# A decoder layer's gated FFN: casts, taps and saves put in another order around a Strassen stage

**Profile.** One profiled execution on the slowest core, in us unless ns is written; L12 is line 12 of the kernel. 1 busy time (PEld: TensorE's weight loads), 2 busy tenths in 40 slices (PEclk: granted clock), 3 DMA queues, 4 the chain that ended last, 5 costly groups with the idle time before them and its releaser, 6 DMA issues.

```text
span 1898.3 us, 31732 instructions
## 1 busy us (share of the span) xinstructions
PE 1807.5 (95%) x11890; PEld 1730.1 (91%) x11890; DVE 1007.4 (53%) x1463; ACT 511.9 (27%) x716; POOL 761.1 (40%) x622
## 2 busy tenths in 40 slices
PE   5899999999999988999999999889999999999996
PEld 4889978788899977999999999889999999999996
DVE  5764244426533325222234379867666667666665
ACT  5210033413411113011121032444444444100002
POOL 2233310022223333433333323588888885333320
PEclk9999999999999989999999999999999999999998
DMA  4121130022222222223234331232222225422302
GB/s 128 46 54 38 47 91 23 12 68 62 62 75 68 68 73 76 74 62 88 73 83 105 120 96 45 68 90 79 67 86 70 78 67 204 147 91 90 109 0 91
DMA packets 167650, 146.09 MB, mean 77 GB/s; under 512 B 14598, under 2 KB 150507, under 8 KB 167526
## 3 DMA queue, kind: packets, MB, share of 16 engines
q1 hardware_dynamic: 163468, 130.73, 23.1%
q10 hardware_dynamic: 4092, 14.13, 2.0%
HBM read 111.59 MB, written 33.21 MB: 76 GB/s over the span
## 4 chain that ended last, share of the span: by engine, by line
PE 67%; POOL 13%; DVE 10%; issue 5%; ACT 2%; DMA 1%; POOLq 1%; ACTq 0%; SPq 0%; DVEq 0%
PE ps L2415 13%; PE ps L2421 12%; PE ps L2418 12%; PE ps L2852 5%; POOL w_lo L1196 3%; POOL w_hi L1196 2%; POOL slot L1196 2%; PE pt L2999 2%; PE pt L3001 2%; PE pt L3000 2%; PE ps L2999 2%; PE ps L2624 2%; POOL s_tmp L1226 2%; PE ps L3000 2%; PE ps L3001 2%
## 5 line engine op out<-in xcount | busy, mean ns | idle before, releaser
L2415 PE MATMUL ps<-h_hi,w_hi 128*128 128x352 f32 x1608 | 363.0, 334 | 11.3 <-POOL w_lo L1063 6.7
L1056 POOL TENSOR_TENSOR mark<-eps 128x1 f32<-128x1 f32 x123 | 38.3, 311 | 825.9 <-PE ps L2421 297.8
L2421 PE MATMUL ps<-h_hi,w_lo 128*128 128x352 f32 x1608 | 349.4, 325 | 0.0
L2418 PE MATMUL ps<-h_lo,w_hi 128*128 128x352 f32 x1608 | 349.3, 326 | 0.0
L2415 PEld LDWEIGHTS ps<-h_hi,w_hi 128*128 128x128 f32 x1608 | 270.2, 191 | 23.3 <-issue 12.3
L2421 PEld LDWEIGHTS ps<-h_hi,w_lo 128*128 128x128 f32 x1608 | 278.2, 190 | 0.0
L2418 PEld LDWEIGHTS ps<-h_lo,w_hi 128*128 128x128 f32 x1608 | 276.2, 190 | 0.0
L1063 POOL TENSOR_TENSOR w_lo<-w_raw,w_hi 128x1024 fp32r<-128x1024 f32 x69 | 179.2, 2597 | 5.5
L2220 DVE SCALAR_TENSOR_TENSOR cv<-ext,pv,cv 128x1072 f32<-128x1072 f32 x88 | 160.1, 1819 | 9.4 <-DVE fstate L2218 2.0
L2337 DVE TENSOR_TENSOR x_acc<-x_acc,pt 128x352 f32<-128x352 f32 x136 | 70.9, 521 | 50.0 <-PE pt L3001 47.2
L2337 DVE TENSOR_TENSOR x_acc<-x_acc,ps 128x352 f32<-128x352 f32 x128 | 66.7, 521 | 41.8 <-PE ps L3001 37.8
(11 more groups left out here) (435 smaller groups left out, 3941.8 us busy)
## 6 DMA issues: line engine op xcount, KB each, us to landing
w_raw<-in_w_in SPq DMA_DIRECT2D x52, 512.0 KB, 4.3
w_raw<-in_ffn_up SPq DMA_DIRECT2D x26, 512.0 KB, 4.5
act_in<-act_dram SPq DMA_DIRECT2D x11, 1056.0 KB, 5.0
act_dram<-cv SPq DMA_DIRECT2D x22, 512.0 KB, 2.7
y_all<-in_ffn_up SPq DMA_DIRECT2D x18, 512.0 KB, 4.6
gates_dram<-y_all ACTq DMA_DIRECT2D x16, 528.0 KB, 2.7
cst<-gates_dram SPq DMA_DIRECT2D x16, 528.0 KB, 3.6
w_raw<-in_ffn_down SPq DMA_DIRECT2D x12, 512.0 KB, 3.9
```

What stands on the lines that cost most here:

```text
L2415: mm(dst[:, c, 0:CH], f_hi[n][:, k, :], h_hi[:, k, tok], start=k == 0, stop=False)
L2418: mm(dst[:, c, 0:CH], f_hi[n][:, k, :], h_lo[:, k, tok], start=False, stop=False)
L2421: last = mm(dst[:, c, 0:CH], f_lo[n][:, k, :], h_hi[:, k, tok], start=False, stop=k == KD - 1)
```

**Starting point.**

| | us |
|---|---|
| median of 3 runs | 1902.24 (1900.17 to 1904.72) |
| profiled execution | 1900.17, span 1898.3 |
| PE busy | 1807.5 (95%) |
| DVE busy | 1007.4 (53%) |
| POOL busy | 761.1 (40%) |
| ACT busy | 511.9 (27%) |
| granted TensorE clock, mean | 0.984 |

**Reference program.**

```python
h2 = rmsnorm(x, w['norm2_g'])
up = h2 @ w['ffn_up']                        # 1024 -> 2 x 2816 columns
up_ext = jnp.concatenate([ffn_hist, up], axis=1)
g_ff, u_ff = jnp.split(causal_dwconv(up_ext, w['ffn_conv_w'], w['ffn_conv_b']), 2, axis=-1)
x = x + (jax.nn.silu(g_ff) * u_ff) @ w['ffn_down']
```

**Patch.** The buffer `e1`, which lay in `rstd`, moves to a part of `y_all`, so `left_save` no longer waits for the last plain block to be read. The casts of the first Strassen pair are all done by ScalarE before its `left_save`, and GpSimd waits for all seven right-hand operands before slot 3 of that pair. x1 is normalized in one piece, and sums, taps and block reads of the plain part are interleaved anew; the quarters are lowered in another order. In each later pair, the cast of slot 2 for the next pair stands behind the silu and `first_half_out` on ScalarE (it stood ahead of them), and on VectorE the Y read after the second product stands between the two later taps (it stood ahead of both), and the read after the fourth stands behind the gate product (it stood ahead of it). The tail of the stage is reordered to match.

```diff
--- before.py
+++ after.py
@@ -583,8 +583,7 @@
     slots += [x[:, :, :, :] for x in slot_y]
     pair_raw = [[w_raw[n][:, :, :] for n in range(2)],
                 [y_flat[:, 3072 + 1024 * n:4096 + 1024 * n].rearrange("p (k n) -> p k n", k=KD) for n in range(2)]]
-    e1 = rstd[:, 0:TH]
-    u2, u3 = (y_flat[:, 5120 + TH * n:5120 + TH * n + TH] for n in range(2))
+    e1, u2, u3 = (y_flat[:, 5120 + TH * n:5120 + TH * n + TH] for n in range(3))
 
     def by_bank(x):
         return x.rearrange("p (c n) -> p c n", c=2)
@@ -1198,10 +1197,8 @@
         def slot_unused(q, n):
 
             if isinstance(q[0], int) and pair_of(q) == 0:
-                if n == 3:
-                    gp.wait_ge(up_full, 2 * NPL)
-                else:
-                    gp.wait_ge(right_split, 7)
+                gp.wait_ge(up_full, 2 * NPL)
+                gp.wait_ge(right_split, 7)
             else:
                 gp.wait_ge(p_full, of(q, 7, n + 1 - 7))
 
@@ -1616,24 +1613,23 @@
         plain_tap(1, 1)
         gate_silu(1, 3)
         sum_upper(OP_T2)
+        plain_tap(2, 0)
         sum_upper(OP_T4)
-        plain_tap(2, 0)
         plain_tap(2, 1)
         gate_silu(2, 5)
+        plain_tap(3, 0)
+        gate_silu(3, 7)
         cast((0, 0), 0, 0)
         cast((0, 0), 0, 1)
-        plain_tap(3, 0)
-        for q in range(3):
+        for q in range(4):
             quarter_upper(q)
-        cast((0, 0), 0, 2)
-        quarter_upper(Q_T3)
+        for n in range(2, 7):
+            cast((0, 0), 0, n)
 
         def left_save(q):
 
             act.wait_ge(p_full, of(q, 7, 1))
-            if isinstance(q[0], int) and pair_of(q) == 0:
-                act.wait_ge(up_read, 2 * NPL)
-            else:
+            if not (isinstance(q[0], int) and pair_of(q) == 0):
                 act.wait_ge(u_read, of(q, 5, -1))
             od.run(sc.activation(by_bank(e1), ps[0][:, 0:2, 0:CC], ACT.Copy), x_read)
 
@@ -1649,25 +1645,20 @@
             first = isinstance(i, int) and pair_of(q) == 0
             e = pair_of(q, NPL)
             left_save(q)
-            if first:
-                cast(q, 0, 3)
-                gate_silu(NPL - 1, 2 * NPL - 1)
-                plain_tap(NPL - 1, 1)
-                for n in range(4, 7):
-                    cast(q, 0, n)
             if nxt is not None:
                 cast(nxt, (s + 1) % 2, 0)
-            if not first:
+            if first:
+                plain_tap(NPL - 1, 1)
+            else:
                 first_tap(pair_of(q, NPL - 1), 0, None, (u_read, of(q, 5, 0)),
                           of(q, 2, 2 * NPL - 3 if isinstance(i, int) and pair_of(q) == 1 else 2 * NPL - 2))
             if nxt is not None:
                 cast(nxt, (s + 1) % 2, 1)
-                cast(nxt, (s + 1) % 2, 2)
             if not first:
                 gate_silu(None, of(q, 2, 2 * NPL))
-            first_half_out(q, 2 * NPL - 1 if first else of(q, 2, 2 * NPL))
+            first_half_out(q, 2 * NPL if first else of(q, 2, 2 * NPL))
             if nxt is not None:
-                for n in range(3, 6):
+                for n in range(2, 6):
                     cast(nxt, (s + 1) % 2, n)
             else:
                 act_upper(0, 0)
@@ -2227,10 +2218,10 @@
             od.run(v.tensor_tensor(gate, gate, up, ALU.mult))
             od.run(v.tensor_tensor(act_n[:, :].rearrange("p (s n) -> p s n", s=NB), gate_new, up_new, ALU.mult), prod_done)
 
-        def normalize_x1(lo, hi):
+        def normalize_x1():
 
             dve.wait_ge(x1_sent, 16 * KD)
-            for k in range(lo, hi):
+            for k in range(KD):
                 od.run(v.scalar_tensor_tensor(x1[:, k, :], x1[:, k, :], pv[:, PV_G2 + k:PV_G2 + k + 1], rstd,
                                               ALU.mult, ALU.mult))
 
@@ -2248,37 +2239,34 @@
 
         dve.wait_ge(h2_split, KD)
         ffn_tokens(0, 0)
-        normalize_x1(0, 2)
+        normalize_x1()
+        later_tap(0, 0, 1)
         ffn_tokens(0, 1)
-        normalize_x1(2, 6)
-        later_tap(0, 0, 1)
+        od.run(v.tensor_tensor(raw_sum(OP_T1), x_part(0, 1), x_part(0, 0), ALU.subtract), t_added)
+        later_tap(0, 1, 2)
+        ffn_product(1)
+        od.run(v.tensor_tensor(x_part(0, 1), x_part(1, 1), x_part(0, 1), ALU.subtract), t_added)
         ffn_tokens(1, 0)
-        normalize_x1(6, KD)
-        later_tap(0, 1, 2)
-        od.run(v.tensor_tensor(raw_sum(OP_T1), x_part(0, 1), x_part(0, 0), ALU.subtract), t_added)
-        ffn_product(1)
-        ffn_tokens(1, 1)
-        od.run(v.tensor_tensor(x_part(0, 1), x_part(1, 1), x_part(0, 1), ALU.subtract), t_added)
         od.run(v.tensor_tensor(raw_sum(OP_T2), x_part(1, 1), raw_sum(OP_T1), ALU.subtract), t_added)
         later_tap(1, 0, 3)
         sum_lower(OP_T1)
-        ffn_tokens(2, 0)
+        ffn_tokens(1, 1)
         od.run(v.tensor_tensor(raw_sum(OP_T4), x_part(1, 0), raw_sum(OP_T2), ALU.subtract), t_added)
         later_tap(1, 1, 4)
         ffn_product(2)
         sum_lower(OP_T2)
-        ffn_tokens(2, 1)
+        ffn_tokens(2, 0)
         later_tap(2, 0, 5)
         sum_lower(OP_T4)
+        ffn_tokens(2, 1)
         later_tap(2, 1, 6)
         ffn_product(3)
         ffn_tokens(3, 0)
         later_tap(3, 0, 7)
-        quarter_lower(Q_B11)
-        quarter_lower(Q_B21)
+        for q in range(3):
+            quarter_lower(q)
         ffn_tokens(3, 1)
         quarter_lower(Q_T3)
-        quarter_lower(Q_B22)
 
         def part_out(q, n, dst, add):
 
@@ -2301,25 +2289,24 @@
             i, s = q
             first = isinstance(i, int) and pair_of(q) == 0
             e = pair_of(q, NPL)
-            if not first:
+            if first:
+                dve.wait_ge(x_read, 1)
+                part_out(q, 1, by_bank(u2), by_bank(e1))
+                later_tap(NPL - 1, 1, 2 * NPL)
+                ffn_product(NPL)
+            else:
                 second_half_out((i, s - 1), 6, 0, u2)
-            dve.wait_ge(x_read, of(q, 2, 1))
-            part_out(q, 1, by_bank(u2), by_bank(e1))
-            if first:
-                later_tap(NPL - 1, 1, 2 * NPL)
-            else:
-                later_tap(pair_of(q, NPL - 1), 0, of(q, 2, 2 * NPL))
+                later_tap(pair_of(q, NPL - 1), 0, of(q, 2, 2 * NPL), (1,))
+                dve.wait_ge(x_read, of(q, 2, 1))
+                part_out(q, 1, by_bank(u2), by_bank(e1))
+                later_tap(pair_of(q, NPL - 1), 0, None, (2,))
+                ffn_product(pair_of(q, NPL))
             part_out(q, 3, by_bank(u3), by_bank(e1))
-            if not first:
-                ffn_product(pair_of(q, NPL))
             if extra is not None:
                 extra()
             second_half_out(q, 4, 1, u3)
-            if first:
-                ffn_product(NPL)
             part_out(q, 5, by_bank(ext[1][:, FH:FH + TH]), by_bank(e1))
-            if extra is None:
-                later_tap(e, 1, of(q, 2, 2 * NPL + 1))
+            later_tap(e, 1, of(q, 2, 2 * NPL + 1))
 
         def act_lower(i, s):
 
@@ -2347,20 +2334,17 @@
         st_pair((NST // 2 - 1, 0))
         st_pair((NST // 2 - 1, 1), lambda: act_lower(0, 0))
         second_half_out((NST // 2 - 1, 1), 6, 0, u2)
-        later_tap(NFF - 1, 1, 2 * NFF - 1, (1,))
         dve.wait_ge(ld_x1[0], 16)
         dve.wait_ge(ld_x1[1], 16)
         ffn_sums(0, 0, down_sets(), 0, 2)
-        later_tap(NFF - 1, 1, None, (2,))
+        later_tap(NFF - 1, 0, 2 * NFF, (1,))
         ffn_sums(0, 0, down_sets(), 2, 4)
-        later_tap(NFF - 1, 0, 2 * NFF, (1,))
-        ffn_sums(0, 0, down_sets(), 4, 7)
         later_tap(NFF - 1, 0, None, (2,))
-        ffn_sums(0, 0, down_sets(), 7, 11)
+        ffn_sums(0, 0, down_sets(), 4, 8)
         ffn_product(NFF)
-        ffn_sums(0, 0, down_sets(), 11, 15)
+        ffn_sums(0, 0, down_sets(), 8, 12)
         act_lower(0, 1)
-        ffn_sums(0, 0, down_sets(), 15, 24)
+        ffn_sums(0, 0, down_sets(), 12, 24)
 
         def down_group(i, s):
 
@@ -2956,7 +2940,7 @@
                 pe.wait_ge(a_split, of(q, 7, n + 1))
                 if first:
                     if n in (0, 2, 3, 6):
-                        pe.wait_ge(right_split, {0: 4, 2: 5, 3: 6, 6: 7}[n])
+                        pe.wait_ge(right_split, {0: 4, 2: 5, 3: 7, 6: 6}[n])
                     else:
                         pe.wait_ge(right_split, {1: 2, 4: 1, 5: 3}[n])
                 if first and n < 2:
```

**After the run.** Slower: a run takes 2.7% more time than it did.

The changed kernel took 1953.33 us (median of 4 runs), the kernel before 1903.48 us beside it: ratio 1.0271, 95% interval 1.0225 to 1.0318. It is slower, as forecast, but by 50 us where 13 were forecast, and outside the range of 1902 to 1928 us.

What follows compares the result with a forecast made beforehand. The prediction took GpSimd to bound the loop, 21.0 us a pair becoming 22.0: 16 us lost over 16 pairs. With 3 us gained in the head and an even tail, 13 us slower: 1915 us, range 1902 to 1928.

Steps and rivals of the forecast that it cites:

- GpSimd as the pace of the loop: Loop: GpSimd's subtraction for slot 3 recurs every 21.0 us and sets the time of a pair.
- booked 0.8 us: Loop, VectorE: the PSUM read placed between the two taps adds 0.8 us on the way to the silu.
- The ring through cast 2: Loop: Z read, silu, late cast 2, remainder and next GpSimd subtraction close at 22.5 to 23.5 us, taken as 22.0.
- the taps speed up where GpSimd idles: Loop, VectorE: the second tap runs uncontended as GpSimd idles before cast 2, hence 22.0 us a pair.
- 3 us gained: Head of the Strassen stage: earlier first product and shorter second-pair wait, less a later third product, net 3 us gained.
- its own case for the other side: Faster taps close the loop in 21.0 us, only the head counts, 6 us gained: 1896 us; chance of faster 0.17.
- earlier sums and quarters start the first product 5 us sooner: Head: TensorE's 5.66 us idle before the first product shrinks, and that product starts about 5 us sooner.
- The forecast for the third product of the first pair: Head: seven casts before left_save, and slot 3 waiting for the last quarter, start this product some 4 us later.
- The 5.82 us wait of the second pair: Head: TensorE's wait for left_save behind the last cast mostly goes, as GpSimd runs earlier into pair 1.
- The forecast that the tail is even: End of the stage: the reordered tail neither gains nor loses time.
- The sign of the whole: Whole kernel: slower by 13 us, with chances slower 0.72, same 0.11, faster 0.17.
- the edit on which it rested: Loop, ScalarE: cast 2 behind silu and first_half_out, the main part of 1.0 us more in each of 16 pairs.

Runs made afterwards that it cites:

- GpSimd's earlier start on slot 3: Kernel with only the head changed, but GpSimd's slot 3 wait in the first pair as before the change: 1908.29 us, ratio 1.0017.

**Why the prediction was wrong.**

**The main cause of the outcome.** In the changed loop VectorE reads the Y banks only after it has waited for ScalarE's first tap and done one later tap. TensorE's fourth product needs that read, because it adds to the same banks, and so starts about 2.1 us late in each pair. With this one read moved, and all else as before the change, the kernel took 1951.61 us against 1902.92; the whole change took 1953.33 us. Putting it back in the changed kernel took 31.2 us off (1922.12 us).

**What bounds the loop.** The prediction had GpSimd as the pace of the loop, at 21.0 us a pair, and asked only how the change would lengthen the chain through GpSimd. It did not ask who waits for the read that the change moves. After the change TensorE's fourth product paces, by a ring of 22.9 us, a chain of waits that comes back to that product one pair later. A pair has a gate half and an up half; the ring is three products (9.1), cast 5 and the up half's first tap (3.1), its two later taps (5.0), the Z read (1.4), the gate half's first tap (1.8), one later tap (1.7), the Y read (0.8). This is the step that failed. GpSimd was the pace only in part even before the change: TensorE was busy for 331.4 of the loop's 333.1 us, the first pairs took 20.55 us with no wait on TensorE, and only later ones took 20.55 and 21.45 us in turn, which makes the 21.0. So any new wait of TensorE went into the time almost in full. That the ring really runs through the other half's taps was shown by leaving one of them out of the kernel with the read moved: 40.2 us came back (1951.61 to 1911.41), although that tap ends 7.6 us ahead of the read.

**The price of the moved read.** The prediction booked 0.8 us, about the length of the read (0.7), as an addition to the way from the Z read to the silu. The way to the read itself was not priced. Before the change, the read follows the Z read at once. VectorE's timeline of the kernel before:

```profile
1418.31 0.43 DVE L2294 TENSOR_TENSOR ext<-pt,y_all 128x264 f32<-128x264 f32 x1
...
1419.62 0.71 DVE L2286 TENSOR_TENSOR y_all<-ps,cst 128x528 f32<-128x528 f32 x1 [0.21 <-DVE ext L2296]
1421.45 0.17 DVE L2218 COPY fstate<-ext 128x18 f32 x1 [1.12 <-ACT cv L1570]
```

and TensorE's, where the fourth product starts:

```profile
1421.65 0.41 PE L2972 MATMUL ps<-hq_hi,w_lo 128*128 128x264 f32 x2
```

The read ends at 1420.33 and TensorE needs it at 1421.65: 1.3 us to spare. After the change it starts 4.9 us after the Z read began (1374.09 to 1379.00) instead of 1.3 us (1418.31 to 1419.62). 3.6 us later, with 1.3 to spare, leaves 2.3 us of waiting; 2.1 were measured. That the read would come too late could be seen in the trace of before: the first later tap cannot start ahead of the copy at 1421.45, and TensorE needs the read's end at 1421.65. That such a wait is then lost in every pair takes one step more, to see that the delay comes back through the sixth product, cast 5 and the up half's taps.

**The clock.** The prediction left TensorE's clock in the loop out. The stretch of the fourth product in two neighbouring pairs of the changed kernel (columns: stretch, length, busy time of each engine, granted clock, DMA):

```profile
1379.00:1384.00 5.00, 4.24 (x22) 4.24 (x23) 3.46 (x4) 2.35 (x3) 1.07 (x2) 0.66 0.00 0
1356.00:1361.00 5.00, 4.15 (x34) 4.15 (x35) 3.46 (x4) 2.35 (x3) 1.00 (x1) 1.00 0.00 0
```

After waits of much the same length the granted clock fell to a mean of 0.66 in one pair (a wait of 2.10 us) and stayed at 1.00, which is 2.4 GHz, in the other (2.17 us). In the pair with the fall two matmuls take 0.44 us from their start to the next for a part of the time, the 1.2 GHz level, and otherwise 0.24 to 0.25. Nine of the 16 pairs have such a fall; eight of them take about 24.4 us instead of 22.9, and the ninth, the last, 22.6, as TensorE waits only 0.30 us at its end. In these 16 pairs TensorE's busy time rose from 331.4 to 345.8 us for the same work, 14.4 us, and its idle time from 1.7 to 30.7 us, 29.0 us: together the loop's 43.4.

**The ring through cast 2.** The prediction's own mechanism was that GpSimd, with cast 2 behind the silu, waits for that cast and starts its next subtraction later, at 1.0 us a pair. It exists, and was sized too large and put first: worked out at 22.5 to 23.5 us and taken as 22.0, it turned in 21.3. With only cast 2 moved behind the silu, the pair went from 20.8 to 21.3 us and the kernel to 1911.56 us against 1902.92: 0.5 us a pair where 1.0 was forecast. GpSimd waited 21.9 us for the cast in 14 pairs. In the changed kernel this ring is hidden behind the longer one: the Y read alone costs 48.7 us, cast 2 alone 8.6, the head alone 6.5 (1909.42 us), together 63.8, and the whole change costs 50. The loops say so more directly: 23.6 us a pair with the read alone, 23.5 with the whole change.

One part of the reasoning held: the taps speed up where GpSimd idles. In the changed loop the tap beside an idle GpSimd takes 1.33 us (at 1379.85, GpSimd idle from 1379.91 to 1383.84), and one beside a working GpSimd 2.33 us (at 1369.09). The Trainium skill, page "GPSIMD Engine Reference", section "Specifications", says that GpSimd shares its SBUF interfaces with VectorE, with contention when VectorE reads two SBUF inputs; the trace agrees, with these two numbers.

**The head.** The prediction had 3 us gained (and 6 in its own case for the other side); with the head alone changed, the kernel lost 6.5 us (1909.42 against 1902.92), 8.3 us in the trace. The step that failed was that earlier sums and quarters start the first product 5 us sooner: it starts 5.7 us later (1220.92 against 1215.23). It needs the low part of the first quarter, which VectorE makes out of the high part that ScalarE makes. Rows of the changed kernel, ScalarE's high parts of the quarters and VectorE's low parts:

```profile
1216.39 7.96 ACT L1586 ACTIVATE hq_hi<-y_all 128x2112 fp32r<-128x2112 f32 x4
1218.46 7.14 DVE L2237 TENSOR_TENSOR hq_lo<-y_all,hq_hi 128x2112 fp32r<-128x2112 f32 x3 [4.61 <-ACT hq_hi L1586]
```

The kernel before:

```profile
1209.76 5.96 ACT L1589 ACTIVATE hq_hi<-y_all 128x2112 fp32r<-128x2112 f32 x3
1212.77 4.75 DVE L2246 TENSOR_TENSOR hq_lo<-y_all,hq_hi 128x2112 fp32r<-128x2112 f32 x2
```

ScalarE starts on the quarters 6.6 us later, because a silu, which waits 3.11 us for VectorE's taps, and two casts now stand between them and the last tap ahead of them. VectorE waits 4.61 us for the first of them and starts 5.7 us later (1218.46 against 1212.77), as much as the first product. The other 1.1 us come from the plain blocks, which run later. VectorE normalizes x1 in one piece:

```profile
1135.08 13.60 DVE L2225 SCALAR_TENSOR_TENSOR y_all<-y_all,pv,cst 128x1056 f32<-128x1056 f32 x8
```

and reads the next plain block only at 1151.68, where the kernel before did at 1138.82. TensorE waits for that, 3.28 us before the next plain block and 1.20 us before a later one, neither of which was there before; yet the last block of these to be tapped ahead of the quarters comes only 1.1 us later (ScalarE's first tap at 1209.55 against 1208.44). The forecast for the third product of the first pair was right in kind and far too small: left_save stands behind seven casts, TensorE waits for it, 8.18 us, and the product starts 14.9 us later than before (1238.78 against 1223.89) and not 4. The 5.82 us wait of the second pair did go. No run took the parts of the head's new order one by one; GpSimd's earlier start on slot 3 gave 1.7 us in the trace, and in the times its interval overlaps with that of the head without it.

The forecast that the tail is even held (+0.8 us). The sign of the whole was right too, but mostly by a cause that the prediction did not have: the edit on which it rested gives 8.6 of the 50 us when it is made alone, and the head, forecast as a gain, adds to the loss.

**What to carry to other kernels.**

When an operation is moved behind another, price it by its consumer: take the time at which the consumer needs its result, and the latest end of everything that it now stands behind, waits for other engines included; its own length says little. Here a read of 0.7 us moved behind a wait and a tap, came 3.6 us later where 1.3 us were to spare, and cost 48.7 us in the 17 pairs where it moved. In a loop follow the delay round once: if it comes back to its own consumer, every turn pays it, and the engine that seemed to pace the loop before is no guide. The costs of the edits did not add up (63.8 us alone, 50 together), as a shorter ring hides behind a longer one; so each edit should be tried alone.

**What the runs showed of the hardware that was not expected.**

After idle gaps of only 2.1 us, one in each pair, TensorE's granted clock fell in about half of the pairs, and at waits of nearly the same length (2.10 us against 2.17) it fell in one pair and not in the other. In the kernels whose waits in the loop were shorter (at most 0.2 us before the change, 1.3 us with cast 2 alone moved), the granted clock of the loop stayed at 1.00. The falls cost 14 of the 43 us of the loop, and they make equal turns of a loop unequal (22.9 and 24.4 us).
